# Mixed stage of a two-layer hybrid trunk: all masks on VectorE, a new order of units, the modulation moved in, and the scan's expanded queries computed on GpSimd

### What does this kernel compute?

```python
h = rms_norm(x, norm_w) * (1 + scale) + shift        # shift, scale, gate = silu(c) @ ada_w + ada_b
p = split_proj(h @ w_in)                             # columns of four head groups A, B, C, D
# A: gated linear attention, both directions, in chunks
inter = einsum('bhtd,bhde->bhte', qc * exp(cum), s)
scores = einsum('bhtd,bhsd,bhtsd->bhts', qc, kc, decay)
s_new = exp(last) * s + einsum('bhsd,bhse->bhde', kc * exp(last - cum), vc)
# B: 2-D Fourier mixing      C: banded attention, window 128, rope, sink, context keys
# D: 2-D neighbourhood attention, 8 rows x 16 columns, learned bias per offset, context keys
x = x + gate * (concat(a*silu(ga), b*silu(gb), c*silu(gc), d*silu(gd)) @ w_out)
```

### Which lines change?

- All masks of a D item go to VectorE; GpSimd has none.
- `Q4` is made by one GpSimd multiplication of 128x512 elements for each full step (`qt` read four times, times a 0/1 column for each head), in place of four DMAs; the tile is no longer cleared beforehand.
- The units of a slot are in another order: chunk 0, `os`, `fs`, `qk`, chunk 1, `at`, `value`, chunk 2, `zc`, `fe`, masks, `ok`, `fr`, `q4`, the gate multiplication of GpSimd (`gated`, until now part of `value`), chunk 3, masks, `y`, `mod` or `turn`.
- The modulation of layer 1 (eight blocks) leaves the output projection of layer 0 and follows the four blocks of layer 0's gate in the mix stage of layer 0, one block in five slots. The output projection's results go round six PSUM banks.

```diff
-NMOD = 4
+NMOD = [12, 4]
+MODSTEP = [5, 5]
...
                     elif p:
-                        it.md = [(1, 0, 512, 0)]
-                        it.mp = [(k, 0, it.w[k], (k - 1) * 512) for k in range(2, len(it.banks))]
+                        it.md = [(k, 0, it.w[k], (k - 1) * 512) for k in range(1, len(it.banks))]
...
             chunk(0)
-            phase(('os', 5), ('fs', 5), ('qk', 2))
+            phase(('os', 5))
+            phase(('fs', 5))
+            phase(('qk', 2))
             chunk(1)
-            mask()
-            phase(('at', 4), ('fe', 6))
+            phase(('at', 4))
             if prev:
                 put('value', prev)
+                normed.append(prev)
             chunk(2)
-            mask()
             if t < n or 0 <= t - 1 < n:
                 put('zc', (at(t), at(t - 1)))
-            phase(('fr', 5), ('q4', 2))
+            phase(('fe', 6))
+            mask()
+            phase(('ok', 4))
+            mask()
+            phase(('fr', 5))
+            phase(('q4', 2))
+            gated()
             chunk(3)
             mask()
-            phase(('ok', 4), ('y', 6))
-            mask()
...
+            phase(('y', 6))
+            mods(t)
...
-        return 2048 + q * 256
+        return (l, 2048 + q * 256) if q < 4 else (1, (q - 4) * 256)
...
-                for h in range(4):
-                    p, c = slice(32 * h, 32 * h + 32), slice(128 * h, 128 * h + 128)
-                    e.dma_start(out=a.Q4[r][p, c], in_=a.qt[r][p, :]).then_inc(g.q4[r].sem, 16)
...
+            elif u.what == 'q4':
...
+                e.tensor_tensor(out=a.Q4[r].rearrange("p (h t) -> p h t", h=4),
+                                in0=bc(a.qt[r].unsqueeze(1), [128, 4, 128]),
+                                in1=bc(a.blk[:, 256:260].unsqueeze(2), [128, 4, 128]), op=ALU.mult).then_inc(g.q4.sem, 1)
```

159 lines of the change are left out of this document (48 added, 111 removed).

### What did one profiled run look like?

The page is one execution under the profiler, slowest core; times in us unless marked ns, Lnnn a source line. Parts: engine busy times, 40 slices in busy tenths (PEclk is TensorE's granted clock), DMA queues, the critical chain, the costliest instruction groups (busy, mean ns, idle before and its releaser), DMA issues.

```text
span 2410.1 us, 44673 instructions; the slowest of 8 cores (2383.8 to 2410.1 us)
## 1 busy us (share of the span) xinstructions
PE 1622.1 (67%) x12084; PEld 914.2 (38%) x12244; DVE 1215.0 (50%) x3168; ACT 1246.2 (52%) x2617; POOL 890.1 (37%) x1144
## 2 busy tenths in 40 slices
PE   5399999990566666562838783499977266663647
PEld 1154445540334444341623331255545133332523
DVE  0156667763355557775832221267775134564732
ACT  1476677752565666663701112577756355663511
POOL 0124444455244447775040001134452334465101
PEclk8699999995676666665669897699988577776569
DMA  8424443316432223315047767433333722213267
GB/s 279 138 79 101 115 118 98 99 62 193 128 109 65 70 69 83 83 52 163 12 164 238 254 221 267 140 93 102 103 107 121 217 66 81 76 46 80 80 195 241
DMA packets 200324, 301.64 MB, mean 125 GB/s; under 512 B 46530, under 2 KB 152516, under 8 KB 194644
## 3 DMA queue, kind: packets, MB, share of 16 engines
q1 hardware_dynamic: 179524, 225.99, 31.9%
q0 software_dynamic: 20560, 72.79, 9.2%
HBM read 209.54 MB, written 85.89 MB: 123 GB/s over the span
## 4 chain that ended last, share of the span: by engine, by line
PE 42%; DMA 16%; issue 11%; ACT 10%; DVE 9%; POOL 7%; SPq 4%; DVEq 1%; POOLq 1%; ACTq 0%; another core or an unknown queue 0%
PE psb L616 17%; PE psb L1871 6%; ACT work L1383 4%; DMA work<-Ymix 4%; DMA work<-wp 4%; POOL work L1577 4%; DMA work<-xin 3%; PE psb L1275 3%; PE psb L598 2%; PE psb L1255 1%; PE psb L1695 1%; ACT work L671 1%; PE psb L1346 1%; PE psb L1679 1%; PE psb L1854 1%
## 5 line engine op out<-in xcount | busy, mean ns | idle before, releaser
L616 PE MATMUL psb<-work 128*128 128x512 bf16 (+2 forms) x2698 | 587.5, 377 | 16.3 <-ACT work L681 13.0
L616 PEld LDWEIGHTS psb<-work 128*128 128x128 bf16 x2752 | 272.1, 99 | 317.5 <-issue 29.7
L1383 ACT ACTIVATE work<-psb 128x1024 bf16<-128x1024 f32 (+2 forms) x334 | 293.0, 898 | 92.5 <-PE psb L1255 91.4
L1275 PE MATMUL psb<-work 128*128 128x65 bf16 x2300 | 128.3, 230 | 129.3 <-POOL work L1577 113.4
L1255 PE MATMUL psb<-work 64*128 64x256 bf16 (+1 forms) x1324 | 141.0, 317 | 105.5 <-DMA work<-Gs 70.7
L1871 PE MATMUL psb<-work 128*128 128x512 bf16 x775 | 192.4, 404 | 1.7 <-issue 0.4
L1467 DVE TENSOR_TENSOR work<-work 128x512 bf16<-128x512 bf16 x144 | 92.3, 642 | 191.2 <-ACT work L1383 191.0
L1938 DVE TENSOR_TENSOR work<-psb,work 128x512 f32<-128x512 f32 x100 | 69.2, 692 | 227.1 <-PE psb L1871 227.1
L1911 ACT ACTIVATE work<-psb 128x1024 bf16<-128x1024 bf16 x50 | 51.2, 1024 | 251.6 <-PE psb L1854 251.6
L671 ACT ACTIVATE work<-psb,keep 128x128 bf16<-128x128 f32 x488 | 174.7, 444 | 2.0 <-PE psb L598 2.0
L887 POOL TENSOR_TENSOR work<-work 128x384 f32<-128x384 f32 x54 | 59.5, 1102 | 311.7 <-DVE work L810 311.6
(11 more groups left out here) (176 smaller groups left out, 3406.2 us busy)
## 6 DMA issues: line engine op xcount, KB each, us to landing
work<-xin SPq DMA_DIRECT2D x68, 512.0 KB, 5.4
work<-X SPq DMA_DIRECT2D x50, 512.0 KB, 4.5
work<-wp SPq DMA_DIRECT2D x16, 1552.0 KB, 8.8
work<-ada_w SPq DMA_DIRECT2D x24, 1024.0 KB, 8.1
X<-work POOLq DMA_DIRECT2D x34, 512.0 KB, 7.0
work<-Aqkv SPq DMA_DIRECT2D x53, 256.0 KB, 3.4
work<-Ymix SPq DMA_DIRECT2D x50, 256.0 KB, 5.0
Gs<-work POOLq DMA_DIRECT2D x12, 1024.0 KB, 5.6
```

Source lines behind the costliest of these rows:

```text
L616: mm = e.matmul(ps[2 + m % 4][:, 0:hi - lo], lhsT=p.hT[i % 3][:, q, :], rhs=p.W[:, q, lo:hi], start=(q == 0), stop=(q == 7))
L1275: mm = e.matmul(ps[4][:, o0:o0 + 65], lhsT=v.PT[(it.pt0 + k) % NPT][:, h, c0:c0 + 128], rhs=V[pslot(kt // 2)][:, kt % 2, hv * 66:hv * 66 + ...
L1383: e.activation(out=v.PT[b % NPT][:, :, 0:w], in_=self.ps4[:, i:i + 2, 0:w], func=AF.Exp).then_inc(t.ex.sem, 1)
```

### What were the times without the change?

| what | value |
|---|---|
| time of the three runs shown | 2476.37 us median (2407.48 to 2483.59) |
| time of the profiled execution | 2411.63 us |
| its span (slowest core) | 2410.1 us |
| spans of the other cores | 2383.8 to 2405.3 us |
| busy in the span: PE, PEld | 1622.1 us (67%), 914.2 us (38%) |
| DVE, ACT, POOL | 1215.0 us (50%), 1246.2 us (52%), 890.1 us (37%) |
| granted TensorE clock, mean | 0.785 |
| moved by DMA | 301.64 MB, mean 125 GB/s |

### Faster or slower?

The edit saved 5.9% of the run time.

The changed kernel is faster: 2272.07 us median of 4 runs (2261.88 to 2280.96), ratio to the kernel before 0.9408, 95% interval 0.9324 to 0.9493. (The runs of before beside it, 2407.48 to 2483.59, hold some disturbed ones, which the ratio leaves out.) The profiled execution took 2280.96 us, its span 2279.4, in place of 2411.6 and 2410.1: 131 us less, where 123 were forecast.

The account below looks back on a forecast made before the run. The prediction took in-order engines' waits, chiefly TensorE's `value` on GpSimd's mask, to bound the mix stage, with DMA leaned on in the output projection. 58 + 24 - 38 + 49 + 30 = 123 us off 2411.6 gave 2289 us, range 2225 to 2362.

Parts of the forecast that it names:

- Masks, 58 + 24 us: Layer 0's mix stage: pairs of slots fall to 10.6 and 13.0 us, saving 58 us in the first half, 24 in the second.
- New order: I add nothing: Mix stages: the new order of units fits within the 10.6 us pair and adds no gain or loss.
- The modulation, 38 us: Layer 0's mix stage: twelve blocks at 4.0 us in place of four at 2.5 lose 38 us.
- The output projection, 49 us: Layer 0's output projection: 33 tiles at 4.76 us in place of 6.25 win 49 us.
- Layer 1, 30 us: Layer 1's mix stage: waits on the decay's low half and the mask go, 30 of 40 us kept.
- The queries: Mix stages: `Q4` on GpSimd, 1.25 us each, is hidden; it would cost something from 3.1 us on.
- Rival B: Mix stages: the wait moves to VectorE's last mask; 1.5 us saved per pair, 0.5 in the second half; 2354 us; chance 0.22.
- Rival C: Layer 0's mix stage: VectorE and GpSimd take turns at memory; second half saves 0.7 us per pair; 2301 us; chance 0.16.
- Rival D: Mix stages: more than the wait goes, clock stays up, pairs fall to 9.1 and 11.8 us; 2232 us; chance 0.12.
- Rival E: Mix stages: VectorE's queue bounds the loop, seven instructions per pair delayed by GpSimd; at 0.8 us each 2453 us; chance 0.04.

Follow-up runs that it names:

- masks alone: Kernel before with one edit, all masks of a D item on VectorE; order, queries by DMA and modulation as before: ratio 0.9636, first mix stage 409 us.
- order-only kernel: Kernel before with the new order of units, late gate included; masks, queries and modulation as before: ratio 0.9807, first mix stage 441 us.
- queries-twice run: Changed kernel with GpSimd's product for the expanded queries made twice into the same tile: ratio 0.9531, first mix stage 421 us.
- gate-early run: Changed kernel with GpSimd's gate issued at `value` again, ahead of the low half of the decay and the queries: ratio 0.9570, first mix stage 421 us.

### Why was the prediction right or wrong?

The time, 2289 forecast and 2281 in the profiled execution, is near because misses of both signs cancel; that nearness is luck. By the stages: the first mix stage won 62 us (forecast 58 + 24 - 38 = 44), the output projection 47 (49), the second mix stage 21 (30).

- **Masks, 58 + 24 us: the mechanism right, the size off.** The pair fell to 10.83 and 13.03 us with masks alone (10.6 and 13.0 forecast). "There are 32 masked D items in layer 0, about 16 on each side": the step that failed is this count, taken for every pair, while the row of the wait has 24 times. 55 us came.
- **"New order: I add nothing": failed.** Added to the masks it is worth 20 us in the first stage (409 to 389, the queries moved in that step too) and 10 in the second (248 to 238). The prediction looked for new waits of TensorE and found none, and in the first stage TensorE's idle time did not fall in that step, it rose (96 to 112 us); what fell is the time of the other matmuls (301 to 264), with a granted clock of 0.80 to 0.85 in place of 0.75 to 0.80. The order also moves which GpSimd instruction meets which VectorE instruction, and the gate early takes 19 us back, 16 of them by slower matmuls. How the order changes the clock isn't shown.
- **The modulation, 38 us: mis-sized.** The eight added blocks cost 13 us, 32 at the forecast's price; what the four old ones cost in the new order no run shows. "That cover is gone, and I take 4.0 us for each" is the step that failed: 3.5 us, measured by doubling, is what a block costs where nothing covers it, and in the changed kernel 13 of 32 us were still covered by idle time and 7 more came back by faster matmuls.
- **The output projection, 49 us: right.** 47 us, and a tile at 4.81 us where 4.76 was taken from layer 1.
- **Layer 1, 30 us: too much.** 21 came. The low half of the decay kept 13.9 of 27.7 us, and `kt` rose from 23.9 to 37.7: the row named it as what would be late next, and only 10 us were set aside for it.
- **The queries: even, not hidden.** At 1.09 us (1.25 estimated) the product costs no more than the DMAs did, but only since the masks left; beside them it costs 32 us. And "it would cost something from (13.0 - 6.8) / 2 = 3.1 us on" failed: made twice, 2.1 us in a step, it cost 19 us in the first stage and 8 in the second.
- **Rival B** came in part: 18.6 us of waits on VectorE's mask, 1.2 us each, under the 1.5 that was to decide for it. No rival named the larger one, 31 us more of waits on ScalarE's exponentials; it goes with the new order (49.5 us in the order-only kernel, 26.2 with masks only, from 640 to 1060 us).
- **Rival C** is real and was mispriced. The state product, its own sign, got faster (0.846 to 0.492 us), so taking turns eased where GpSimd's masks had been. Yet more GpSimd work still costs VectorE (22 us for 68 in the queries-twice run), and the gate's place alone costs it 25 us (126.2 to 151.5). The Trainium skill's rule (SBUF — State Buffer, section Who interferes with whom), that the one which comes second is fully blocked whichever engine it is, agrees with the two timelines above: 1.26 us for the mask that came second, 0.43 for the one that came first. It also has a VectorE instruction with at most one input in SBUF free of this, outside modes that use both ports; the state update, which reads PSUM, takes 0.47 to 0.48 us in all the kernels shown here.
- **Rival D** came in the first half: the granted clock is 0.89, above the 0.85 that was to tell it, and the pair of 9.18 us is near its floor of 9.1. In the second half (0.75, 12.60 us) and in layer 1 it didn't. The forecast's own pair, 10.6, is near that of the kernels without the added modulation (10.83 and 10.44).
- **Rival E** didn't come. Its price for each collision, 0.62 us, is passed by a single mask in the gate-early run (1.26 - 0.43 = 0.83), but the mean of that mask is only 0.21 us up there (0.712 - 0.502).

### What carries over to other kernels?

Count a stall by the times in the wait's own row, not by the items of the loop. When work moves between VectorE and GpSimd, look at what runs on the other engine at the same moment, not at the sums of busy time: the same instructions in another order differed by 19 us of a stage here. Divide a stage's time into TensorE's matmuls and its idle time before calling a gain a wait that went: here the masks won idle time, and the order won mostly faster matmuls. And an edit that is free beside another one may cost without it, so cost the edits in the order in which they free the queue.

### What did the runs show of the hardware that was not expected?

- Eight more blocks of matmuls, 32 us of TensorE, lengthened a stage of 389 us by only 13: TensorE's idle time fell by 13 us and its other matmuls got 7 us shorter, with the granted clock (680 to 860 us) at 0.87 to 0.91 in place of 0.81 to 0.84. Doubling the blocks brought no more clock and cost 38 us, all that they took.
- The other matmuls of the first mix stage, the same work in each kernel, took 258 to 301 us from kernel to kernel, with the granted clock of the first 40 steps between 0.72 and 0.90.
- VectorE's scaling of 128 x 4 numbers took 0.42 us with the queries on GpSimd and 0.63 with them made twice.
